# A two-layer hybrid decoder trunk: four products taken off or moved on TensorE, and x turned by DMA

## What was changed

It does four things.

1. x of units 4 to 31 is transposed by eight DMAs a unit, issued by SP (`turn_x`), instead of by TensorE and a copy on ScalarE; units 0 to 3 stay as they were.
2. The last product of the inverse (`x12`) moves from behind the output projection into the middle of its second half.
3. The log decays g (f32) are split on GpSimd into three bf16 numbers whose sum stands for g; the products with the triangle mask (for the decay matrix in bank P, and for the cumulative sums, CUM) take these, three bf16 products for each f32 one.
4. The transpose of the inverse's lower block (BT) goes into the bank RO instead of an A bank, so that the A banks have two tenants fewer in each pass (BT and XT).

```diff
@@ a_order @@
-    use("BT", a2)
...
-    use("XT", it <= NU - 5)
+    use("XT", it < 0)
@@ @@
+        def x_turned(x):
+            if x < 4:
+                return a_read("XT", x - 4)
+            return S["xT_in%d" % (x % 2)], 16 * KC * ((x - 4) // 2 + 1)
@@ sp_prog @@
+            def turn_x(x):
+                if x >= 6:
+                    e.wait_ge(*x_turned(x - 2))
+                    e.wait_ge(*a_filled("ZG", x - 6))
+                e.wait_ge(S["xa_in%d" % (x % 4)], 16 * (x // 4 + 1))
+                for kc in range(KC):
+                    e.dma_start(out=xT[:, (x // 2) % 3, kc, chunk_sl(x)], in_=xa[:, x % 4, kc * 128:(kc + 1) * 128],
+                                transpose=True).then_inc(S["xT_in%d" % (x % 2)], 16)
+
+            turn_x(4)
             for n in range(NU + 2):
+                if n + 5 < NU:
+                    turn_x(n + 5)
@@ pool_prog @@
+            def split_g(m):
+                e.wait_ge(S["g_part"], 5 * m + 1)
+                e.tensor_copy(out=gh[:, 0], in_=g4[:]).then_inc(S["g_part"], 1)
+                e.wait_ge(S["g_part"], 5 * m + 2)
+                tt(g4[:], g4[:], gh[:, 0], ALU.subtract).then_inc(S["g_part"], 1)
+                e.wait_ge(S["g_part"], 5 * m + 3)
+                e.tensor_copy(out=gh[:, 1], in_=g4[:]).then_inc(S["g_part"], 1)
+                e.wait_ge(S["g_part"], 5 * m + 4)
+                tt(g4[:], g4[:], gh[:, 1], ALU.subtract).then_inc(S["g_part"], 1)
+                e.wait_ge(S["g_part"], 5 * m + 5)
+                e.tensor_copy(out=gh[:, 2], in_=g4[:]).then_inc(S["g_ready"], 1)
...
-                    tt(g4[:], sp8[:, 4:8], nA[:, layer(m), :], ALU.mult).then_inc(S["g_ready"], 1)
+                    tt(g4[:], sp8[:, 4:8], nA[:, layer(m), :], ALU.mult).then_inc(S["g_part"], 1)
                     e.wait_ge(S["lnk_ready"], m + 1)
                     tt(neglbr[:], sp8[:, 0:4], lnk[:], ALU.add).then_inc(S["neglbr_ready"], 1)
+                    split_g(m)
@@ pe_prog @@
                     for h in range(4):
-                        ins = mm(P[:, h * 128:(h + 1) * 128], g4[:, h:h + 1].broadcast_to([128, 128]), maskLE[:],
-                                 start=False, stop=(h == 3))
+                        for i in range(3):
+                            ins = mm(P[:, h * 128:(h + 1) * 128], gh[:, i, h:h + 1].broadcast_to([128, 128]), mask_bf[:],
+                                     start=False, stop=(h == 3 and i == 2))
...
-                    a_free("BT", it)
-                    bank = a_bank("BT", it)
-                    for h in range(4):
-                        ins = mm(bank[64:128, h * 64:(h + 1) * 64], U[0:64, h, 64:128], idc[0:64, :])
-                    ins.then_inc(a_sem("BT", it, "filled"), 1)
+                    if has_r:
+                        e.wait_ge(S["o1_scaled"], r + 1)
+                    for h in range(4):
+                        ins = mm(RO[64:128, h * 64:(h + 1) * 64], U[0:64, h, 64:128], idc[0:64, :])
+                    ins.then_inc(S["bt_filled"], 1)
...
-                    mm(bank[:, 0:4], maskLE[:], g4[:])
-                    mm(bank[:, 4:8], ones_f[:].broadcast_to([128, 128]), g4[:]).then_inc(a_sem("CUM", it, "filled"), 1)
+                    for i in range(3):
+                        mm(bank[:, 0:4], mask_bf[:], gh[:, i], start=(i == 0), stop=(i == 2))
+                    for i in range(3):
+                        ins = mm(bank[:, 4:8], ones_bf[:].broadcast_to([128, 128]), gh[:, i], start=(i == 0), stop=(i == 2))
+                    ins.then_inc(a_sem("CUM", it, "filled"), 1)
...
+                    if has_p:
+                        e.wait_ge(S["bo_ready"], n + 1)
...
                 if has_r:
-                    out_proj(it, 1, 0, KC)
+                    out_proj(it, 1, 0, 4)
+                if has_p:
+                    e.wait_ge(S["mt_ready"], n + 1)
+                    for h in range(4):
+                        ins = mm(I[0][0:64, 256 + h * 64:256 + (h + 1) * 64], T1s[:, h, :], Ms[:, h, :])
+                    ins.then_inc(S["x12_filled"], 1)
+                if has_r:
+                    out_proj(it, 1, 4, KC)
...
-                if has_p:
-                    e.wait_ge(S["mt_ready"], n + 1)
-                    for h in range(4):
-                        ins = mm(I[0][0:64, 256 + h * 64:256 + (h + 1) * 64], T1s[:, h, :], Ms[:, h, :])
-                    ins.then_inc(S["x12_filled"], 1)
-                if it <= NU - 5:
+                if it < 0:
@@ act_prog @@
-                    evac("BT", it, BO[64:128], h4(a_bank("BT", it)[64:128, 0:256]), AF.Copy)
+                    e.wait_ge(S["bt_filled"], n + 1)
+                    e.copy(out=BO[64:128], in_=h4(RO[64:128, 0:256])).then_inc(S["bo_ready"], 1)
...
+                if has_p:
+                    e.wait_ge(S["x12_filled"], n + 1)
+                    act(TT[0:64, n % 2, :, 64:128], h4(I[0][0:64, 256:512]), AF.Copy, scale=-1.0).then_inc(S["tt_ready"], 1)
                 if a1 and even:
                     evac("GR", it, grT[:], a_bank("GR", it)[0:16, 0:256], AF.Copy)
-                if has_p:
-                    e.wait_ge(S["x12_filled"], n + 1)
-                    act(TT[0:64, n % 2, :, 64:128], h4(I[0][0:64, 256:512]), AF.Copy, scale=-1.0).then_inc(S["tt_ready"], 1)
-                if it <= NU - 5:
+                if it < 0:
```

More of the change, by code:

```diff
@@ L28 @@
     "consts_ready", "params_in", "w8_in", "w2_in", "w8_ready", "nA_exp", "nA_ready", "dtb_ready", "gb_ready", "gain_ready",
-    "ln_in", "xa_in0", "xa_in1", "xa_in2", "xa_in3", "xr_in0", "xr_in1", "stored0", "stored1",
+    "ln_in", "xa_in0", "xa_in1", "xa_in2", "xa_in3", "xT_in0", "xT_in1", "xr_in0", "xr_in1", "stored0", "stored1",
     "a0_filled", "a0_read", "a1_filled", "a1_read",
     "halo_set", "halo_kept", "dgw_ready",
-    "sq_ready", "e8_ready", "sp_ready", "lnk_ready", "g_ready", "neglbr_ready", "cc_ready", "E_ready",
+    "sq_ready", "e8_ready", "sp_ready", "lnk_ready", "g_ready", "g_part", "neglbr_ready", "cc_ready", "E_ready",
     "et_filled", "et_ready", "ets_ready", "o1_filled", "z_filled", "z_ready", "kk_filled", "qk_filled", "tr_filled",
     "kvp_ready", "u_ready", "x0_ready", "sq16_ready", "attn_ready", "S_filled", "o2_filled", "o1_scaled", "ot_ready", "S32_ready", "Sbf_ready",
-    "ltr_filled", "l_ready", "lev_filled", "lu_ready", "x_ready", "t32_filled", "t32_ready", "x1t_ready", "x12a_filled", "x64_ready", "mt_filled", "mt_ready", "x12_filled", "tt_ready",
+    "ltr_filled", "bt_filled", "bo_ready", "l_ready", "lev_filled", "lu_ready", "x_ready", "t32_filled", "t32_ready", "x1t_ready", "x12a_filled", "x64_ready", "mt_filled", "mt_ready", "x12_filled", "tt_ready",
     "w_filled", "wT_ready",
@@ L189, in build @@
         g4 = sb("g4", [128, 4])
+        gh = sb("gh", [128, 3, 4], BF16)
+        mask_bf = sb("mask_bf", [128, 128], BF16)
         neglbr = sb("neglbr", [128, 4])
@@ L296, in load_x @@
                 if n >= 4:
-                    e.wait_ge(*a_filled("XT", n - 8))
+                    e.wait_ge(*(a_filled("XT", n - 8) if n < 8 else x_turned(n - 4)))
                 if layer(n):
@@ L352, in pool_prog @@
             e.tensor_copy(out=negU[:], in_=ET[:, 1, :])
+            e.tensor_copy(out=mask_bf[:], in_=maskLE[:])
             tt(idc[:], ident[:, 0:64], ident[:, 64:128], ALU.add).then_inc(S["keep_ones"], 1)
@@ L524, in pj @@
                     if k == 0:
-                        e.wait_ge(*a_read("XT", 2 * b - 3))
+                        e.wait_ge(*x_turned(2 * b))
+                        e.wait_ge(*x_turned(2 * b + 1))
                 else:
@@ L667, in pe_prog @@
                         e.wait_ge(S["w8_ready"], 1)
-                    e.wait_ge(*a_read("XT", m - 4))
+                    e.wait_ge(*x_turned(m))
                     a_free("SM", it)
@@ L1001, in act_prog @@
                     silu(it, 3)
-                if a1 and even:
-                    evac("GR", it, grT[:], a_bank("GR", it)[0:16, 0:256], AF.Copy)
                 if has_p:
@@ L1006, in act_prog @@
                     act(TT[0:64, n % 2, :, 64:128], h4(I[0][0:64, 256:512]), AF.Copy, scale=-1.0).then_inc(S["tt_ready"], 1)
-                if it <= NU - 5:
+                if a1 and even:
+                    evac("GR", it, grT[:], a_bank("GR", it)[0:16, 0:256], AF.Copy)
+                if it < 0:
                     x4 = it + 4
```

## What the kernel has to compute

```python
proj = jnp.einsum("btd,de->bte", x, w_in)                 # 3608 columns
q, k, v = silu(causal_short_conv(dn_qkv))                 # DeltaNet: 4 heads of 128
q = l2norm(q) * 128 ** -0.5;  k = l2norm(k)
g = -exp(dn_a_log) * softplus(dn_a + dn_dt_bias)          # log decay per head and token
G = cumsum(g within a chunk)
lower = I + where(strict, (k_beta @ k.T) * exp(G_i - G_j), 0)
u, w = triangular_solve(lower, [v_beta, k_beta * exp(G)])
S, o_dn = chunked scan with u, w, attn, exp(G)
o_gla = gla_chunked(gq, gk, gv, log_sigmoid(gate) / 16)   # 4 heads, dk 64, dv 128
o = concat(head_rms_norm(o_dn) * silu(z), head_rms_norm(o_gla) * silu(z_gla))
x = layer_norm(alpha * x + o @ w_out)
```

## The kernel as it stood

| | |
|---|---|
| median of 3 runs | 1220.51 us (1220.05 to 1290.12) |
| profiled execution's own time | 1219.6 us |
| its span (slowest core) | 1218.1 us |
| spans of the 8 cores | 1207.5 to 1218.1 us |
| granted TensorE clock, by core | 0.974 to 0.982 |
| PE (matmul) busy | 1105.6 us, 91% |
| DVE / ACT / POOL busy | 681.4 / 667.6 / 547.4 us |
| chain that ended last | PE 71%, ACT 9%, issue 8%, DVE 6%, POOL 2%, DMA 2% |

### One profiled run, no edit

One profiled execution on the slowest core, in us unless ns is written; L12 is line 12 of the kernel. 1 busy time (PEld: TensorE's weight loads), 2 busy tenths in 40 slices (PEclk: granted clock), 3 DMA queues, 4 the chain that ended last, 5 costly groups with the idle time before them and its releaser, 6 DMA issues.

```text
span 1218.1 us, 50388 instructions; the slowest of 8 cores (1207.5 to 1218.1 us)
## 1 busy us (share of the span) xinstructions
PE 1105.6 (91%) x19824; PEld 811.1 (67%) x19824; DVE 681.4 (56%) x1546; ACT 667.6 (55%) x1909; POOL 547.4 (45%) x871
## 2 busy tenths in 40 slices
PE   5779999999999999998989999999999999999873
PEld 4557776776777677676766777676767777676541
DVE  0225656566665656655546665656566565657554
ACT  2426565655656565555555656555555655655542
POOL 8524444445543453544435453454445434444222
PEclk9889999999999999999999999999999999999886
DMA  9993011111111111155162221111111011111110
GB/s 137 172 175 54 11 45 47 45 40 43 31 39 34 45 46 46 37 99 96 45 110 77 41 68 29 46 45 46 39 45 44 5 37 37 37 37 37 37 37 35
DMA packets 18116, 66.32 MB, mean 54 GB/s; under 512 B 2640, under 2 KB 2784, under 8 KB 15584
## 3 DMA queue, kind: packets, MB, share of 16 engines
q0 software_dynamic: 7376, 27.38, 14.6%
q1 hardware_dynamic: 10512, 35.72, 8.8%
HBM read 73.69 MB, written 16.78 MB: 74 GB/s over the span
## 4 chain that ended last, share of the span: by engine, by line
PE 71%; ACT 9%; issue 8%; DVE 6%; POOL 2%; DMA 2%; POOLq 0%; ACTq 0%; DVEq 0%
PE A L511 47%; PE I L511 13%; PE P L511 4%; PE RO L511 2%; DMA w<-w_t 2%; PE RA L511 2%; DVE gB L1129 2%; DVE og L1021 1%; PE A L846 1%; ACT og L859 1%; ACT L859 1%; ACT vG L859 1%; PE TB L805 1%; POOL rs L288 1%; DVE qhz L1021 1%
## 5 line engine op out<-in xcount | busy, mean ns | idle before, releaser
L511 PE MATMUL A<-xT,w 128*128 128x256 bf16 (+1 forms) x2176 | 277.1, 276 | 18.1 <-DMA w<-w_slabs 5.9
L511 PEld LDWEIGHTS A<-xT,w 128*128 128x128 bf16 (+1 forms) x2176 | 200.5, 98 | 54.9 <-issue 27.3
L511 PE MATMUL A<-w,xT 128*128 128x512 bf16 (+1 forms) x1024 | 197.8, 332 | 6.7 <-POOL w L332 3.7
L288 POOL TENSOR_TENSOR dgw<-ident,convw 128x1024 fp32r<-128x1024 f32 x96 | 181.6, 1892 | 0.0
L511 PEld LDWEIGHTS A<-w,xT 128*128 128x128 bf16 x1024 | 80.9, 98 | 81.3 <-issue 11.7
L511 PE MATMUL A<-w,oT 128*128 128x512 bf16 x512 | 125.0, 388 | 3.4 <-ACT oT L859 2.4
L511 PE MATMUL I<-V 32*32 32x32 f32 (+1 forms) x7168 | 102.0, 202 | 25.9 <-DVE V L1018 14.5
L511 PE MATMUL A<-raw,dgw 128*128 128x256 f32 x768 | 115.0, 292 | 10.7 <-issue 6.8
L511 PEld LDWEIGHTS I<-V 32*32 32x32 f32 x7168 | 87.2, 108 | 46.9 <-issue 41.5
L511 PEld LDWEIGHTS A<-raw,dgw 128*128 128x128 f32 x768 | 97.7, 190 | 17.3 <-issue 15.8
L1021 DVE SCALAR_TENSOR_TENSOR xr<-xr,A 128x512 f32<-128x512 f32 x64 | 44.0, 687 | 108.6 <-PE A L511 108.6
(11 more groups left out here) (177 smaller groups left out, 2351.5 us busy)
## 6 DMA issues: line engine op xcount, KB each, us to landing
w<-w_slabs POOLq DMA_DIRECT2D x18, 1024.0 KB, 24.6
xr<-x SPq DMA_DIRECT2D x32, 512.0 KB, 3.9
xa<-x POOLq DMA_DIRECT2D x32, 256.0 KB, 4.1
x<-xr SPq DMA_DIRECT2D x16, 512.0 KB, 2.7
y<-xr SPq DMA_DIRECT2D x16, 512.0 KB, 2.7
lng<-ln_g SPq DMA_DIRECT2D x2, 512.0 KB, 12.5
lnb<-ln_b SPq DMA_DIRECT2D x2, 512.0 KB, 17.6
w<-w_t POOLq DMA_DIRECT2D x1, 96.0 KB, 25.7
```

What stands on the lines that cost most here:

```text
L288: return e.tensor_tensor(out=out, in0=in0, in1=in1, op=op)
L511: return e.matmul(out, lhsT=lhsT, rhs=rhs, start=start, stop=stop)
```

## A guess before measuring

TensorE, busy 91% of the span, was taken to bound the kernel; savings of 25, 10 and 14 us sum to 49, less 5 for new waits, giving 1176 us, between 1155 and 1206.

## On the chip

Faster: a run takes 1.1% less time than it did.

| | before | after |
|---|---|---|
| median | 1220.51 us | 1208.72 us |
| ratio after/before, 95% interval | | 0.9885 (0.9868 to 0.9901) |
| profiled execution's own time | 1219.6 us | 1206.56 us |
| its span (slowest core) | 1218.1 us | 1205.0 us |
| spans of the 8 cores | 1207.5 to 1218.1 us | 1191.0 to 1205.0 us |

A forecast was written before the change was run, and what follows sets the result against it.

The forecast's parts named there:

- the 1.63 forecast: TensorE's gain per pass from three cuts: transposes of x 0.89 us, decay matrix 0.31, cumulative sums 0.43.
- all new waits together: Allowance for some tighter passes and a brief wait in the output projection: 5 us taken off the gain.
- whether g would be ready when the sums want it: GpSimd: g made at 600.47, five new steps at 0.20 us each end near 602, before the sums at 603.59.
- the transposes: Pass end on TensorE: eight transposes of x and an idle 0.28 go, 0.89 us in 28 passes, 25 us.
- the decay matrix: Its f32 products take 1.03 us, twelve bf16 ones should take 0.72: 0.31 in 32 passes, 10 us.
- the sums: Cumulative sums to next projection: 0.79 us falls to at most 0.36 with six bf16 products; 0.43, 14 us in 32 passes.
- a brief wait for two copies: Middle of the output projection, where the moved product goes: TensorE may wait briefly; covered by the 5 us taken off.
- the strongest way to a slower kernel: Eight transposing DMAs at 6 us, one after another, overrun a 37 us pass: 28 units cost 11 us each, near 1480; slower 0.08.

## Review

### Why the prediction was wrong

A pass of the loop takes one chunk of 128 tokens through all engines; even and odd passes hold different halves of the projections, and the gates' scan stands in the odd ones alone. V<-idc,U is VectorE's first step of the triangle's inverse, in four instructions; its third level is a row of 64 small TensorE products.

**The main cause.** The split of the log decays put five small steps into GpSimd's list, so that in odd passes its second weight product for the convolution (1.90 us) ran while VectorE wanted V<-idc,U. VectorE stood until GpSimd was done: 2.08 us instead of 1.16. The delay went through a scan, two exponentials and a table load to the inverse's third level, where TensorE waited 1.88 us instead of 0.35, and the odd passes gained 0.11 us instead of the 1.63 forecast. With the weight product held back until the scan was done, and nothing else altered, the kernel took 1186.69 us instead of 1208.72 (0.9746 and 0.9885 of the kernel before, each timed beside it), which is within the forecast's range of 1155 to 1206; the five steps alone, added to the kernel before with no product reading them, made it 1.0% slower. So the collision is shown from both sides.

**What collides.** In the changed kernel's trace, 99 of the 128 instructions V<-idc,U start beside no weight product and take 0.28 us (median). 29 start while one runs and take 1.11 (median), at most 1.89: in odd passes mostly 1.19, in even ones, where the product is nearly done, mostly 0.4. All but one of the 29 end 0.14 us behind the product, whatever their start. Other instructions do not care: kG, kdec and vp, VectorE's scaled keys and values, overlap a weight product 29 or 30 times each and take 0.68 us with and without it. V<-idc,U reads two tensors in SBUF; those three read one in SBUF and one in PSUM. The Trainium skill says on its page "SBUF — State Buffer", section "Who interferes with whom", that a VectorE instruction with two SBUF inputs contends with a GpSimd instruction that reads SBUF; by its section "Summary: rules for kernel authors" the second one to issue waits until the first is done. The trace agrees: in the odd pass that began at 588.29 us the weight product ended at 599.77, the first of the four V<-idc,U at 599.91 after 1.19 us, and the other three took 0.28 each.

**The step that failed.** The prediction held that what leaves TensorE's list in a pass is gained unless a new wait takes its place, and it priced all new waits together at 5 us. On GpSimd it asked one question, whether g would be ready when the sums want it. It is: in the pass above, the last step ended at 595.32 and the sums began at 596.57. It did not ask what stands behind g in GpSimd's list and with what that would then coincide; that wait came at the third level and cost each odd pass 0.91 us (33.89 with it, 32.98 with the weight product held back), 13.7 us in 15 passes. The steps were also priced at their length, 0.20 us, while they come every 0.33 us; the error, some 0.7 us for the five, did not delay the sums.

**A pass is not one number.** The second step that failed: the prediction took a saving on TensorE as gained in every pass. For even passes the sum was right, with some luck in its terms (below): 1.63 us forecast, 1.77 measured (36.43 to 34.66). In odd passes VectorE's and ScalarE's chain also carries the gates' scan and exponentials, and it sets the third level: with the collision out, level 3 starts at 17.08 us with the short bf16 products and at 17.09 with the f32 ones. There the faster sums and decay matrix buy nothing, and the odd passes gain 1.02 us (34.00 to 32.98) where 1.63 were expected: 0.21 up to level 3 (17.29 before), the rest behind it, where the transposes of x stood. The idle 0.35 us in front of that level was in the trace of before and was passed over.

**The account, a core's mean from its 2nd to its 31st pass.** Before 1030.1 us, after 1014.7. 14 even passes at 1.77 give 24.8 us, 15 odd ones at 0.11 give 1.7. The half clock, time at the lower of TensorE's two levels (1.2 GHz), takes back some: 26.0 us of it a core against 7.7. The granted clock there is half, and sixteen projection products took 3.46 us where they take 1.91, so up to half of that time is lost: an estimate of up to 9 us, for which the prediction had no term. 24.8 + 1.7 - 9 is 17.5, beside 15.4 measured. At the forecast 1.63 the same 29 passes would have given 47.3 us; the odd passes lost 22.8 of that, 13.7 to the collision and 9.1 to the chain ahead of level 3. With the weight product held back it is 995.5 us: 15 passes at 0.91 give 13.7, and half of the 12.8 us less of half clock another 6.4, together 20.1 beside 19.2 measured. Of the half clock, 7.7 us stood in odd passes away from the change of layer, in 18 of 88 such passes on the 8 cores, right behind the wait of 1.77 to 1.88 us for level 3. Neither the kernel before nor any of the three experiments had any there, so this part comes with the collision in the changed kernel; why 18 passes fell and 70 did not is not shown. The rest stood in the 2nd pass and around the change of layer, where the kernel before had its 7.7 us, and its cause stays open.

**What the prediction had right.** The three cuts on TensorE came to 1.76 us at the places where they were made, 1.63 forecast: the transposes gave their 0.89, the decay matrix 0.25 of 0.31, the sums 0.62 instead of 0.43, so two errors of the sum nearly cancel. In the middle of the output projection, where the forecast feared a brief wait for two copies, TensorE stands idle in one pass only (3.31 us in pass 17, beside the change of layer). The transposing DMAs, which the prediction named as the strongest way to a slower kernel at 6 us each, stayed off the path. In the changed kernel SyncE's queue shows them so (start, us, count):

```profile
650.40 10.35 SPq L276 DMA_TRANSPOSE xT<-xa  x8
```

Eight take 10 to 12 us to issue in most passes (19.5 at the change of layer, 34.3 in the first pass), each lands 2.9 us after its issue (median), a pass lasts some 34, and the trace puts no wait of TensorE down to one. What the change is worth without its third part: 1192.81 us, ratio 0.9795, more than with it. What the split adds once the collision is out is small: 0.9746 against 0.9795, and the two intervals overlap.

Open: whether a shorter chain to level 3 in odd passes would let the bf16 products count there too, and what causes the half clock around the change of layer.

### What to carry to other kernels

Before work is added to an engine off the critical path, follow its list further than the result that you want from it: what is pushed later there, and which instruction of another engine will then run beside it. On this chip look first for VectorE instructions that read two SBUF tensors beside long GpSimd instructions; one wait on a semaphore, put so that the two do not meet, was worth 1.4% here. And where passes alternate, make the sum for each kind of pass, with the wait that ends last in each.

### What the runs showed of the hardware that was not expected

- V<-idc,U is not the only VectorE instruction with two SBUF tensors that is drawn out beside GpSimd's weight product. og<-ot,rs,zD (VectorE's gating of the outputs) meets one in 14 places of the changed kernel and ends 0.15 us behind it in all 14: it takes 2.05 us in ten of them, where the two start within 0.01 us of each other, and 0.35 us clear of the product. The kernel before has 14 such places too. The scan took 2.40 us instead of 1.23 in the one place where it met a weight product. In the profile this time counts as busy, not as a wait.
- Dependent GpSimd steps on 128x4 numbers take 0.19 to 0.20 us each, but follow each other at 0.33 us.
- Idle times of TensorE of 1.77 to 1.88 us for level 3 were followed by its lower clock level in 18 of 88 odd passes away from the change of layer (sixteen products in 3.46 us instead of 1.91). With an idle time of 1.24 us at the same place, in the kernel before with the split added, it never fell in these passes.
